# Attention stage: another order of query tiles, mask rows, score banks and semaphore, and softmax scaling moved ahead of the transposes

### Which function is being tuned?

```python
def mla_core(q_nope, q_pe, k_nope, k_pe, v, mask):
    s = (jnp.einsum('bqhd,bkhd->bhqk', q_nope, k_nope)
         + jnp.einsum('bqhr,bkr->bhqk', q_pe, k_pe)).astype(jnp.float32) * MLA_SCALE
    if mask is not None:
        s = jnp.where(mask, s, -jnp.inf)
    p = jax.nn.softmax(s, axis=-1).astype(v.dtype)
    return jnp.einsum('bhqk,bkhd->bqhd', p, v)

def diff_core(q, k, v, lam, mask):
    s = jnp.einsum('bqhcd,bkhcd->bchqk', q, k).astype(jnp.float32) * DIFF_SCALE
...
    p = jax.nn.softmax(s, axis=-1)
    a = (p[:, 0] - lam * p[:, 1]).astype(v.dtype)
    return jnp.einsum('bhqk,bkhe->bqhe', a, v)

# then: output projection, layer norm, top-2 mixture of 32 experts, layer norm
```

### Which lines change?

Nine query tiles are taken in another order. The mask product of a latent step uses 32 rows, the row group of the rotary product before it, where it used 64. Small differential steps take score banks of their own (5 and 7) from step 41 on, and for that the transposes of differential steps all use bank 4 and their outputs bank 6; the wait ahead of scores names the step that last used its banks. The loads of the value rows signal a semaphore of their own, waited for ahead of the values product and no longer ahead of the scores. In latent steps VectorE multiplies the two probability maps by the reciprocals before they are transposed; the spread reciprocals, their transpose, their copy and the multiplication at the end are gone, and ScalarE copies the output out.

```diff
--- before.py
+++ after.py
@@ -94,12 +94,12 @@
 
 
 
-ORDER = [7, 3, 6, 2, 5, 1, 4, 0, 8]
+ORDER = [7, 0, 6, 1, 5, 2, 4, 8, 3]
 UNITS_M, UNITS_D = HM // 2, HD
 STEPS_M = UNITS_M * len(ORDER)
 STEPS = STEPS_M + UNITS_D * len(ORDER)
 MASK = -2.0 ** 125
-WO_FROM = 6
+WO_FROM, SIX_FROM = 6, STEPS_M + 5
 
 
 class Step:
@@ -120,12 +120,16 @@
         self.v0 = NT if self.last else 0
         self.blocks = (self.keys + P - 1) // P
         self.big = self.blocks > 4
-        self.o_bank = 6 + self.p
+        self.o_bank = 6 if self.diff else 6 + self.p
 
     def bank(self, m, c):
 
         if self.big:
             return 2 * m + c
+        if self.diff and self.r == 8:
+            return m
+        if self.n >= SIX_FROM:
+            return (5, 7)[m]
         return m if Step(self.n - 1).big else 2 + m
 
     def turns(self):
@@ -134,14 +138,14 @@
             return [(0, half) for half in range(1 + self.big)]
         return [(0, 0), (0, 1), (1, 0), (1, 1)] if self.big else [(0, 0), (1, 0)]
 
-    def late(self, m):
-
-        return m == 1 and self.big
+    def late(self, m, half):
+
+        return half == 1 if self.diff else m == 1 and self.big
 
     def turn_bank(self, m, half):
-        if self.big:
-            return 4 + half
-        return 4 + m if not self.diff else 4 if self.last else 5
+        if self.diff:
+            return 4
+        return 4 + half if self.big else 4 + m
 
     def by_vector(self, m, half):
 
@@ -164,6 +168,21 @@
 
 
 TURNED, BANK_BEFORE = count_turns()
+
+
+def before_scores():
+
+
+    user, before = {}, []
+    for n in range(STEPS):
+        a = Step(n)
+        mine = [(a.bank(m, c), 2 * n + m + 1) for m in range(2) for c in range(1 + a.big)]
+        before.append(max(user.get(bank, 0) for bank, _ in mine))
+        user.update(mine)
+    return before
+
+
+SCORES_BEFORE = before_scores()
 
 
 def turned(n):
@@ -278,7 +297,6 @@
         hqr = [place(m2r, f"hqr{p}", [P, TOK]) for p in range(2)]
         for p in range(2):
             pT[p].append(place(m2r, f"pTb{p}", [P, NT, P]))
-        rwide = [place(m2r, f"rwide{p}", [P, 2, VM]) for p in range(3)]
         assert m2r[0] <= ring_base + (KD * 2 * FE + FE // P * D) * 4
 
         m3 = [region]
@@ -366,7 +384,7 @@
             cT_made kpT_made dT_made cT_copied kpT_copied dT_copied q_made kn_made v_made q_copied kn_copied
             v_copied q_roped qT_made qT_copied pads_set pads_out
             ch_dve ch_act ch_pool settled
-            s_made max_done exp_done mix_done t_lo t_hi pT_lo pT_hi o_made om_done od_done r_done rt_copied kpe_in
+            s_made max_done exp_done mix_done t_lo t_hi pT_lo pT_hi o_made om_done od_done r_done sc_done kpe_in
             wo_in wo_hi wo_lo mTl_made ph3_in sub_in hsq_done hrs_done md_done mT_made mT_copied op_made res_done ln_stat ln_rstd
             ln_mul h_done hT_made hT_copied lg_made shift_done exp3_done picks_done hm_done ent_free
             pre_made rows_done cnt_made swp_done
@@ -378,6 +396,7 @@
         cache_s = [sem(f"cache_s{p}") for p in range(2)]
         st_s = [sem(f"st_s{p}") for p in range(2)]
         head_s = [sem(f"head_s{p}") for p in range(2)]
+        hv_s = [sem(f"hv_s{p}") for p in range(2)]
         samp_s = [sem(f"samp_s{p}") for p in range(2)]
         xr_s = [sem(f"xr_s{p}") for p in range(2)]
         h_st = [sem(f"h_st{p}") for p in range(2)]
@@ -543,7 +562,7 @@
                         sp.dma_start(hqr[p][2 * ROPE * h:2 * ROPE * (h + 1), q],
                                      qT_d[2 * j:2 * j + 2, NOPE:QD, q]).then_inc(done, 16)
                     if part == 0:
-                        sp.dma_start(hv[p][:, 0:10, :], v[0:10 * P].rearrange("(t p) v -> p t v", p=P)).then_inc(done, 16)
+                        sp.dma_start(hv[p][:, 0:10, :], v[0:10 * P].rearrange("(t p) v -> p t v", p=P)).then_inc(hv_s[p], 16)
                     else:
                         sp.dma_start(hv[p][0:DEC, 10, :], v[10 * P:KEYS]).then_inc(done, 16)
 
@@ -557,7 +576,7 @@
                     sp.dma_start(hk[p][:, k], dkT_d[h, :, k]).then_inc(done, 16)
                     if part == 0:
                         for dst, src in ((hv[p][:, 0:NT, :], out["new_dv_p"]), (hv[p][:, NT:NT + 2, :], a["cache_diff_v"])):
-                            sp.dma_start(dst, src[0, 0, :, h, :].rearrange("(t p) v -> p t v", p=P)).then_inc(done, 16)
+                            sp.dma_start(dst, src[0, 0, :, h, :].rearrange("(t p) v -> p t v", p=P)).then_inc(hv_s[p], 16)
                     else:
                         sp.dma_start(hv[p][0:DEC, 10, :], out["new_dv_s"][0, 0, :, h, :]).then_inc(done, 16)
 
@@ -802,19 +821,17 @@
                 R = a.rows
                 q, turn_no = slice(a.i * P, a.i * P + R), a.j // 2 + 1
                 if a.r == 0:
-                    pe.wait_ge(head_s[a.hp], 96 * (UNITS_M // 2) + 64 * turn_no if a.diff else 96 * turn_no)
+                    pe.wait_ge(head_s[a.hp], 80 * (UNITS_M // 2) + 32 * turn_no if a.diff else 80 * turn_no)
                 if a.last:
                     pe.wait_ge(samp_s[a.hp], 96 * (UNITS_M // 2) + 48 * turn_no if a.diff else 96 * turn_no)
                 if a.n == 0:
                     pe.wait_ge(S["kpe_in"], 80)
-                if a.n == len(ORDER) - 1:
+                if a.n == ORDER.index(NT):
                     pe.wait_ge(S["kpe_in"], 144)
-                if a.big:
-                    need(pe, S["exp_done"], 2 * a.n)
-                elif Step(a.n - 1).big:
-                    pe.wait_ge(S["exp_done"], 2 * a.n - 1)
-                else:
-                    pe.wait_ge(S["exp_done"], 2 * a.n - 2)
+                need(pe, S["exp_done"], SCORES_BEFORE[a.n])
+                if a.n == SIX_FROM:
+                    pe.wait_ge(S["om_done"], STEPS_M)
+                    pe.wait_ge(S["pT_hi"], turned(STEPS_M - 1)[1])
                 chunks = [(c, a.k0 + 512 * c, a.k0 + min(a.keys, 512 * (c + 1))) for c in range(1 + a.big)]
                 for c, k0, k1 in chunks:
                     for m in range(2):
@@ -834,7 +851,7 @@
                 if not a.last:
                     c, end = int(a.big), a.keys - 512 * a.big
                     for m in range(2):
-                        half = slice(DD * m, DD * (m + 1))
+                        half = slice(DD * m, DD * (m + 1)) if a.diff else slice(ROPE * (2 * c + m), ROPE * (2 * c + m + 1))
                         pe.matmul(ps[:, a.bank(m, c), end - 64:end], hidden[half, :], const[half, C_ONE:C_ONE + 64],
                                   start=False, stop=True).then_inc(S["s_made"], 1)
 
@@ -843,7 +860,7 @@
                 if a.diff:
                     pe.wait_ge(S["mix_done"], a.n - STEPS_M + 1)
                 else:
-                    pe.wait_ge(S["exp_done"], 2 * a.n + m + 1)
+                    pe.wait_ge(S["sc_done"], 2 * a.n + m + 1)
                 if BANK_BEFORE[a.n, m, half] is not None:
                     who, n = BANK_BEFORE[a.n, m, half]
                     pe.wait_ge(S[("pT_lo", "pT_hi")[who]], n)
@@ -855,10 +872,12 @@
             def values(a):
                 for name, n in zip(("pT_lo", "pT_hi"), turned(a.n)):
                     need(pe, S[name], n)
-                if a.n - 2 < STEPS_M:
+                if a.n <= STEPS_M:
                     need(pe, S["om_done"], a.n - 1)
                 else:
-                    pe.wait_ge(S["od_done"], a.n - 1 - STEPS_M)
+                    pe.wait_ge(S["od_done"], a.n - STEPS_M)
+                if a.r == 0:
+                    pe.wait_ge(hv_s[a.hp], 16 * (UNITS_M // 2) + 32 * (a.j // 2 + 1) if a.diff else 16 * (a.j // 2 + 1))
                 for b in range(a.blocks):
                     w = min(P, a.keys - b * P)
                     first, last = b == 0, b == a.blocks - 1
@@ -870,9 +889,6 @@
                             head = slice(VM * m, VM * (m + 1))
                             mm = pe.matmul(ps[head, a.o_bank, 0:a.rows], hv[a.hp][0:w, a.v0 + b, head],
                                       pT[a.p][m][0:w, b, 0:a.rows], start=first, stop=last)
-                if not a.diff:
-                    pe.wait_ge(S["r_done"], a.n + 1)
-                    mm = turn(a.o_bank, P, rwide[a.n % 3][0:a.rows].rearrange("p h v -> p (h v)"), a.rows, P)
                 mm.then_inc(S["o_made"], 1)
 
             def step2(k):
@@ -884,13 +900,13 @@
                     scores(d)
                 if b.exists:
                     for m, half in b.turns():
-                        if not b.late(m):
+                        if not b.late(m, half):
                             turn_p(b, m, half)
                 if a.exists:
                     values(a)
                 if b.exists:
                     for m, half in b.turns():
-                        if b.late(m):
+                        if b.late(m, half):
                             turn_p(b, m, half)
                 if c.exists and not c.diff and d.exists and d.diff:
                     scores(d)
@@ -1188,10 +1204,10 @@
```

(35 more changed lines are left out.)

### What did one profiled run look like?

One profiled execution on the slowest core, in us unless ns is written; L12 is line 12 of the kernel. 1 busy time (PEld: TensorE's weight loads), 2 busy tenths in 40 slices (PEclk: granted clock), 3 DMA queues, 4 the chain that ended last, 5 costly groups with the idle time before them and its releaser, 6 DMA issues. The chain is left out here.

```text
span 1302.7 us, 16656 instructions
## 1 busy us (share of the span) xinstructions
PE 1153.2 (89%) x5833; PEld 764.8 (59%) x5833; DVE 493.6 (38%) x1134; ACT 345.7 (27%) x837; POOL 260.8 (20%) x363
## 2 busy tenths in 40 slices
PE   5799999999399999988887999829999999999955
PEld 4588888888145655666665777624444444444422
DVE  2422222222044445466663778841211222121138
ACT  2312222222024334456653322101111111111112
POOL 0100000000014442233332343321111111111113
PEclk9899999999678989989998989959999999999978
DMA  8612222222653321141102111156999999998455
GB/s 265 203 39 83 83 83 82 82 75 68 168 170 139 76 70 32 37 157 61 60 1 70 68 62 65 41 170 223 342 333 337 344 327 315 318 312 304 159 225 194
DMA packets 166386, 203.44 MB, mean 156 GB/s; under 512 B 34929, under 2 KB 135921, under 8 KB 166321
## 3 DMA queue, kind: packets, MB, share of 16 engines
q1 hardware_dynamic: 156528, 184.71, 43.4%
q0 software_dynamic: 9792, 17.88, 3.7%
HBM read 172.25 MB, written 46.02 MB: 168 GB/s over the span
## 5 line engine op out<-in xcount | busy, mean ns | idle before, releaser
L995 PE MATMUL ps<-wgu,hgT 128*128 128x512 f32 x512 | 226.7, 596 | 1.5 <-DVE hgT L1659 1.5
L995 PEld LDWEIGHTS ps<-wgu,hgT 128*128 128x128 f32 x512 | 95.4, 191 | 110.1 <-issue 110.1
L1472 DVE TENSOR_REDUCE nmax<-ps 128x1 f32<-128x1024 f32 (+5 forms) x144 | 98.1, 722 | 129.1 <-PE ps L838 126.1
L699 PE MATMUL ps<-w_in_sb,xT 128*128 128x512 f32 (+2 forms) x360 | 134.2, 373 | 9.3 <-DVE w_in_rest L1401 9.3
L822 PE MATMUL ps<-hk,hq 64*128 64x512 f32 (+4 forms) x416 | 96.5, 569 | 42.3 <-ACT pr L1176 28.5
L699 PE MATMUL ps<-w_in_sb,xTl 128*128 128x512 f32 (+2 forms) x360 | 128.8, 358 | 0.0
L699 PE MATMUL ps<-w_in_rest,xT 128*128 128x512 f32 (+2 forms) x360 | 127.9, 355 | 0.0
L1013 PE MATMUL ps<-wdn,hidT 128*128 128x512 f32 x256 | 115.3, 593 | 1.1 <-DVE hidT L1671 1.1
L1176 ACT ACTIVATE pr<-ps,nmax 128x1024 f32<-128x1024 f32 (+5 forms) x144 | 101.7, 713 | 31.1 <-DVE nmax L1472 30.2
L1804 POOL TENSOR_TENSOR rsum<-psums,const 128x2 f32<-128x2 f32 (+1 forms) x72 | 53.8, 747 | 268.7 <-ACT pr L1176 268.7
L1665 DVE TENSOR_TENSOR hid<-sil,ps 128x256 f32<-128x256 f32 x32 | 13.5, 422 | 205.7 <-ACT sil L1293 205.7
(11 more groups left out here) (192 smaller groups left out, 1839.3 us busy)
## 6 DMA issues: line engine op xcount, KB each, us to landing
wgu<-in_w_exp_gate SPq DMA_DIRECT2D x32, 1024.0 KB, 7.6
wgu<-in_w_exp_up SPq DMA_DIRECT2D x32, 1024.0 KB, 10.6
wdn<-in_w_exp_down SPq DMA_DIRECT2D x32, 1024.0 KB, 13.8
yy<-pair_d SPq DMA_DIRECT2D x8, 1024.0 KB, 12.2
w_in_raw<-in_w_in SPq DMA_DIRECT2D x3, 2048.0 KB, 10.7
x_in<-in_x_prompt SPq DMA_DIRECT2D x8, 512.0 KB, 3.3
w_raw<-in_w_out SPq DMA_DIRECT2D x1, 4096.0 KB, 14.5
xr<-in_x_prompt SPq DMA_DIRECT2D x8, 512.0 KB, 3.5
```

What stands on the lines that cost most here:

```text
L699: mm = pe.matmul(ps[:, bank, 0:n], x[p][:, k, :].bitcast(F32R), w[:, k, c0:c0 + n].bitcast(F32R), start=k == 0 and i == 0, stop=k == KD - ...
L995: mm = pe.matmul(ps[:, p, :], hgT[p][:, k, :], wgu[w][:, k, :], start=k == 0, stop=k == KD - 1)
L1472: v.tensor_reduce(nmax[a.p][0:R, m:m + 1], sc, AX.X, ALU.max, negate=True).then_inc(S["max_done"], 1)
```

### What were the times without the change?

| | |
|---|---|
| median of three runs | 1309.35 us (1306.5 to 1309.5) |
| profiled execution: its own time | 1304.53 us |
| profiled execution: span of the trace | 1302.7 us |
| TensorE busy | 1153.2 us (89%) |
| VectorE busy | 493.6 us (38%) |
| ScalarE busy | 345.7 us (27%) |
| GpSimd busy | 260.8 us (20%) |
| mean granted TensorE clock | 0.929 of full speed |

### What was predicted before the run?

It took TensorE to set the pace in latent units and the order of waits in differential units; -10 - 2.5 - 4 - 4 + 22 - 10 = -8.5 us gave about 1301, predicted as 1302 us, between 1286 and 1319.

### Did it help?

New time over old: 1.0182, so slower.

The changed kernel takes 1330.52 us (median of four, 1326.47 to 1336.52) against 1307.92 us before (median of four too); the ratio is 1.0182, with a 95% interval of 1.0136 to 1.0228. It is slower by 1.8%. Its profiled execution took 1326.47 us, with a span of 1324.2 us, 21.5 us longer than the 1302.7 us of before.

A forecast was written before the change was run, and what follows sets the result against it.

The forecast's parts named there:

- sum of -8.5 us: Whole kernel: -10 - 2.5 - 4 - 4 + 22 - 10 us, leading to about 1301 us.
- 22 - 10 - 10: Latent steps: 22 us of added stalls, 10 us saved on reciprocals' transposes, about 10 us given back by TensorE's clock.
- the differential part was to gain 4 us: Small differential steps: own score banks remove most of 28.5 us of waits, one transpose bank returns most; 4 us gained.
- the rest of the change in the latent stage was to gain 4 us: Latent steps: the mask product on 32 rows waits for one rotary product, not two; 4 us, an estimate.
- The spread reciprocals' transpose leaves the path and saves 10 us: Each latent step: 0.33 us in the row and about 0.28 us of issue go, 36 times; 10 us.
- The attention starts 2.5 us earlier, as the scores need not wait for the values' load: Attention start: the 13.6 us load wait goes, but VectorE waits for late stores then anyway; 2.5 us counted.
- A scaling of 896 keys takes about 0.75 us: Latent chain before the first transpose: scaling near 0.75 us, within 5.1 us with hand-overs against 2.3 before.
- Stalls of 2.5, 1.7, 0.9 and 0.5 us for the four big tiles of a head pair, 22 us in all: Latent units: TensorE has about 3.4 us of work against a 5.1 us chain; 22 us of stalls in four units.
- TensorE is less busy, so its clock rises and gives back 10 us: Latent units: granted clock rises from 0.87 towards the differential units' 1.00, giving back about 10 us.
- The strongest way to the other side, 1317 us: Whole kernel: clock gives nothing back and the longer chain stalls small steps too, 1317 us; slower by over 0.3% had 0.26.

### Why was the prediction wrong?

It said 1302 us, a little faster, and the kernel takes 1330.5 us, 1.8% slower than before. Against its sum of -8.5 us the traces show +21.5 us. By its own terms: the scaling, with its stalls, the transposes it saves and the clock, was to cost 2 us (22 - 10 - 10) and cost 36.9 us; the differential part was to gain 4 us and cost 13.8 us; the rest of the change in the latent stage was to gain 4 us and gained 25.7 us, which hid part of the miss. The cost of the scaling depends on the rest: put into the kernel before, it cost the latent stage 11.2 us.

**The main cause is the scaling of the latent probabilities ahead of their transposes.** With it alone undone the kernel takes 1289.1 us, 1.0% faster than before, and its latent stage 182.9 us where the changed kernel's takes 219.8 us. On the kernel before, it alone makes the latent stage 11.2 us longer (208.6 to 219.8 us) and the kernel 1.65% slower. The transposes of a latent step now wait for both exponentials, the reciprocal and the scaling; TensorE waits 23.7 us for the scaling in the latent stage, and the clock falls after the longer of those waits. About half of the loss is GpSimd holding the scaling up: with GpSimd's passes over the output weights moved out of the latent stage, that stage took 201.5 us; the remaining 18.6 us over 182.9 us came without such a hold.

**The cost of the differential part is the second cause.** With score banks, transpose banks, output banks and the order of the second half of the transposes put back as before, and all else as changed, the differential stage takes 120.0 us and not 136.2 us. The prediction had counted 4 us of gain. It had seen that the freed score banks take waits away (18.1 us became 6.3 us) and that one transpose bank gives some back, but had put no price on the one output bank, for which the values product waits 9.7 us. Waits account for about half of the 16.2 us; TensorE is also busy 6.7 us longer, at a granted clock of 0.97 and not 1.00. Which of the constraints costs most was not tried apart.

Step by step:

- *The spread reciprocals' transpose leaves the path and saves 10 us.* The transposes went. What they are worth alone was not measured; with them gone and the scaling in their place in the kernel before, its latent stage is 11.2 us longer, so the saving is smaller than the cost of what replaced it.
- *The attention starts 2.5 us earlier, as the scores need not wait for the values' load.* The first scores start at 356.62 us and not 357.12. The wait of 13.1 us is still there, now released by the load of the rotary queries, which lands almost as late. A wait for several loads was put down to the last of them, and the one before it was the next bound. How much the start gains is not settled by one trace each: in the three other kernels with this semaphore the first scores start at 353.4, 354.9 and 355.7 us, and at 356.4 us in the one other kernel without it.
- *A scaling of 896 keys takes about 0.75 us.* Alone it takes 0.68 us, and 1.03 us on average in the changed kernel. The prediction did not count what GpSimd does at that time. Its passes over the output weights run in steps 6 to 21, start right behind the reciprocal that the scaling waits for too, and hold the scaling up: a pair at 768 keys took 3.21 us beside a pass and 1.15 us without. All 72 scalings took 50.0 us, and 33.0 us with the passes moved, which made the latent stage 18.3 us shorter. The Trainium skill, SBUF — State Buffer, section "SBUF: two separate sides", says that VectorE and GpSimd share one pair of ports under an exclusive lock when the VectorE instruction runs in a two-port mode or has two SBUF inputs, so that the later of the two waits for the whole instruction of the other. The 2.06 us added beside a pass of 2.35 us that had begun 0.08 us before the scaling agree with that; which mode the scaling runs in is not shown by a run here.
- *Stalls of 2.5, 1.7, 0.9 and 0.5 us for the four big tiles of a head pair, 22 us in all.* The chain was rightly seen and its bare size overrated: with GpSimd's passes moved away TensorE waits 1.57 us for the tile of 1024 keys and 0.99 us for that of 896, and 12.1 us in all. With the passes the waits of the second head pair were 3.65, 3.06, 2.46 and 2.55 us, and the total came to 23.7 us. The sum was met by chance, by two errors against each other.
- *TensorE is less busy, so its clock rises and gives back 10 us.* This step failed: TensorE got less busy and the clock gave nothing back, with a mean of 0.92 over the latent stage where it had been 0.91. A high busy share is not what lowered it in these traces; with the scaling undone TensorE is busy 96% of the latent stage at a granted clock of 1.00, in the kernel before 96% at 0.91, and in the changed kernel 83% at 0.92. The stretches at 0.50 lie behind waits. Before the change the low mean came mainly from two waits of 1.65 us at ends of head pairs, behind which the clock stood at 0.50 for about 14 and 10 us, and from waits of 2.70 and 2.60 us at the start and the end of the stage. The latent pairs took 48.2, 50.4 and 48.9 us with such a stretch and 42.9 us without. In the changed kernel stretches of 3 to 7 us behind the waits for the scaling took their place. The Trainium skill, TensorE: Matmul & The Clock Gate, section "What's actually happening", calls 1.2 GHz the state of an idle TensorE, and this agrees with the order seen here, a wait first and the half clock behind it.
- *The strongest way to the other side, 1317 us.* It had the clock right, that it gives nothing back, and named a longer chain, but not GpSimd's hold on the scaling, nor the 13.8 us that the differential stage grew.

Why the rest of the change makes the latent stage 25.7 us shorter is settled in part. The trace of the kernel with the scaling undone shows that 24.6 us of that are TensorE's busy time, that its clock is full from 369 us on, 16 us into the stage, and that the longest wait at the end of a pair is 0.76 us and not 1.65 us. The clock explains up to 17 us of it, an estimate from the 35 us at half clock before. That the new order of tiles does this, by more work between the last small scores and the next big ones, is argued and not shown apart from the mask's row group; a kernel with one of the two did not run. The combination that should be best, the scaling and the differential part both undone, about 1289.1 - 16 = 1273 us by these stages, was not tried either.

### What carries over to other kernels?

Before work is moved ahead of an operation on the engine that sets the pace, ask what the chain to it is then and how much work lies between: a multiplication that is cheap on an idle engine cost more here than the transpose it saved, since it joined a serial chain. Look at what the helper engine runs at the same moment, as a pass that starts a moment earlier can hold a short operation for its whole length. And a granted clock below full in a stage where TensorE looks busy is to be traced back, window by window, to the wait in front of it: a head pair of the kernel before took 48.9 us with a wait of 1.65 us and the half clock behind it and 42.9 us without the half clock, 6 us less.

### What was not expected of the hardware?

- The longer waits of TensorE mostly come with a stretch at a granted clock of 0.50 that begins near the wait's end and lasts into the work behind it: about 3 us after a wait of 2.46 us in the changed kernel, about 10 us after one of 1.65 us at the end of a head pair before. In the attention stages of the kernel before, the changed kernel and the one with the scaling undone, 17 of the 25 waits of 1.57 us and more were followed by one. The eight others include one of 1.65 us at 511.8 us in the kernel before, and one of 2.60 and three of 1.68 us with the scaling undone. A wait of 0.76 us was followed by none in three places of three, but two such stretches began behind a wait of 1.10 us near the end of the differential stage.
- VectorE's scaling from SBUF to SBUF takes 0.750 us for 128 x 1024 and 0.278 us for 128 x 128 alone, and up to 2.82 us beside a GpSimd pass of 2.35 us. VectorE's maxima, which read PSUM, kept their 1.086 us for 896 keys. In the differential stage a GpSimd reciprocal that takes 0.69 us alone took up to 1.66 us when it began while VectorE combined the two maps, so the hold works both ways.
